# Second layer's attention: PSUM banks moved from the dense sums to the transposed weights

### What is the reference?

```python
def cross_attention(qm, mk, mv):
    s = jnp.einsum('nqhd,nmhd->nhqm', q, mk).astype(jnp.float32) * (MEM_HEAD_DIM ** -0.5)
    p = jax.nn.softmax(s, axis=-1).astype(mv.dtype)
    o = jnp.einsum('nhqm,nmhd->nqhd', p, mv)

def band_attention(q, kk, vv, sinks, key_valid):
    s = jnp.einsum('nqkgd,njkd->nkgqj', qg, kk).astype(jnp.float32) * (HEAD_DIM ** -0.5)
    ...
    e = jnp.exp(s - m)
    p = e / (jnp.sum(e, axis=-1, keepdims=True) + jnp.exp(sink - m))
    o = jnp.einsum('nkgqj,njkd->nqkgd', p.astype(vv.dtype), vv)

# layer 1
q, k, v, qm = attn_project(hp, attn_w_in[j])
a = swa_prompt(q, k, v, attn_sinks[j])
op = jnp.concatenate([a, cross_attention(qm, mk, mv)], axis=-1) @ attn_w_out[j]
xp = xp + op
xp = xp + swiglu(rmsnorm(xp, norm_ffn[i]), w_gate[i], w_up[i], w_down[i])
```

### What was edited?

Every unit's transposed weights now take their bank from a pool "T", as the others do from theirs, and the code that writes and reads them looks the bank up instead of naming bank 3. In the first layer that pool is bank 3 alone, as before. From the second layer's key projection to the end of its first output projection pass it is banks 2 and 3 in turn, and pool "G" (dense sums and weighted values) is banks 0 and 1 instead of 0, 1 and 2. After that the pools are as before.

```diff
-        self.pools = {"G": [0, 1, 2, 3, 4, 5], "S": [4, 6], "N": [6, 7]}
+        self.pools = {"G": [0, 1, 2, 3, 4, 5], "S": [4, 6], "N": [6, 7], "T": [3]}
...
         if q is not None:
-            self.take(("T", q), 3)
+            self.take(("T", q), "T")
         if v is not None:
             self.take(("PV", v), "G")
...
     p.use("c", [("awin", k) for k in range(4)])
     p.run(len(p.pending))
-    p.pools["G"] = [0, 1, 2]
+    p.pools["G"], p.pools["T"] = [0, 1], [2, 3]
     p.step("caches")
...
     pass1(1, T1)
     ws = [("wo2", 1, k) for k in range(6)]
     p.use("b", ws)
-    p.pools["G"], p.pools["N"] = [0, 1], [2]
+    p.pools["G"], p.pools["N"], p.pools["T"] = [0, 1], [2], [3]
...
-    turnb = banks[3].bitcast(BF16)
+    halfs = [b.bitcast(BF16) for b in banks]
...
             def turn(n):
-                u = units[n]
+                u, turnb = units[n], halfs[p.bank["T", n]]
...
             def turned(n):
-                u, PT = units[n], PTr[n % 2]
+                u, PT, turnb = units[n], PTr[n % 2], halfs[p.bank["T", n]]
```

More of the change, by code:

```diff
@@ L92, in __init__ @@
         self.core = core
-        self.steps, self.weights, self.bank, self.before, self.holder, self.turn = [], [], {}, {}, {}, {"G": 0, "S": 0, "N": 0}
-        self.pools = {"G": [0, 1, 2, 3, 4, 5], "S": [4, 6], "N": [6, 7]}
+        self.steps, self.weights, self.bank, self.before, self.holder, self.turn = [], [], {}, {}, {}, {"G": 0, "S": 0, "N": 0, "T": 0}
+        self.pools = {"G": [0, 1, 2, 3, 4, 5], "S": [4, 6], "N": [6, 7], "T": [3]}
         self.first, self.ends, self.units, self.norms = {}, {}, [], {}
```

### What does the profiler show before the change?

How to read it: one execution, slowest core, us unless ns; L and a number is a source line. 1 busy time by engine, 2 the same in 40 slices (tenths; PEclk the granted TensorE clock), 3 DMA queues, 4 the chain that set the end, 5 groups by cost and what they waited for, 6 DMA issues and landing times.

```text
span 2932.9 us, 48896 instructions; the slowest of 8 cores (2898.2 to 2932.9 us)
## 1 busy us (share of the span) xinstructions
PE 2827.0 (96%) x18810; PEld 1776.5 (61%) x18810; DVE 951.1 (32%) x2000; ACT 487.1 (17%) x1380; POOL 403.6 (14%) x723
## 2 busy tenths in 40 slices
PE   4999999999999999999989898999999999999997
PEld 1556666666666666666656554566666666666664
DVE  1424434441312213122171567554131221312116
ACT  2213202200010000000032554320000000000014
POOL 0012201000000100001001766300001000000100
PEclk8999999999999999999999999999999999999999
DMA  8464547244174451634214522623416354162513
GB/s 197 84 105 80 101 62 136 44 84 90 32 152 70 93 90 24 114 57 93 45 22 89 92 46 41 128 51 73 73 30 115 58 87 73 30 115 44 101 29 123
DMA packets 80856, 232.40 MB, mean 79 GB/s; under 512 B 11680, under 2 KB 26592, under 8 KB 80608
## 3 DMA queue, kind: packets, MB, share of 16 engines
q0 software_dynamic: 60624, 204.79, 40.2%
q1 hardware_dynamic: 20000, 24.41, 2.9%
HBM read 424.80 MB, written 11.11 MB: 149 GB/s over the span
## 4 chain that ended last, share of the span: by engine, by line
PE 93%; DVE 2%; DMA 1%; issue 1%; ACT 1%; SPq 1%; DVEq 0%; POOL 0%; ACTq 0%; POOLq 0%
PE bank L683 89%; DMA sbe_rx<-xe 1%; PE bank L816 1%; ACT sbe_rc L886 1%; DVE sbe_rx L1066 1%; DVE bank L1091 0%; PE bank L703 0%; SPq L1378 0%; ACT sbe_rn L886 0%; PE bank L753 0%; PE bank L748 0%; SPq L1385 0%; DVE sbe_ra L1069 0%; PE bank L783 0%; PE bank L712 0%
## 5 line engine op out<-in xcount | busy, mean ns | idle before, releaser
L683 PE MATMUL bank<-sbe_ra,sbe_rs 128*128 128x364 bf16 (+2 forms) x5840 | 972.0, 318 | 9.5 <-ACT sbe_ra L886 6.6
L683 PE MATMUL bank<-sbe_rb,sbe_rs 128*128 128x364 bf16 (+1 forms) x4608 | 779.1, 319 | 6.5 <-DVE sbe_rb L1069 6.5
L683 PEld LDWEIGHTS bank<-sbe_ra,sbe_rs 128*128 128x128 bf16 x5840 | 569.7, 98 | 342.1 <-issue 23.1
L683 PEld LDWEIGHTS bank<-sbe_rb,sbe_rs 128*128 128x128 bf16 x4608 | 450.4, 98 | 268.4 <-issue 15.4
L1066 DVE TENSOR_TENSOR sbe_rx<-sbe_rx,bank 128x364 f32<-128x364 f32 (+1 forms) x768 | 407.0, 531 | 423.9 <-PE bank L683 414.6
L886 ACT ACTIVATE sbe_rc<-bank 128x364 f32<-128x364 f32 (+5 forms) x332 | 154.1, 466 | 1858.3 <-PE bank L683 1858.3
L683 PE MATMUL bank<-sbe_rb,sbe_rc 128*128 128x364 bf16 (+2 forms) x2048 | 370.5, 318 | 0.0
L683 PE MATMUL bank<-sbe_ra,sbe_rc 128*128 128x364 bf16 (+2 forms) x1888 | 343.1, 317 | 0.0
L1066 DVE TENSOR_TENSOR sbe_rb<-sbe_rc,bank 128x364 bf16<-128x364 f32 (+2 forms) x180 | 90.1, 506 | 576.5 <-PE bank L683 570.5
L683 PEld LDWEIGHTS bank<-sbe_rb,sbe_rc 128*128 128x128 bf16 x2048 | 200.2, 98 | 116.0 <-issue 0.2
L1066 DVE TENSOR_TENSOR sbe_ra<-sbe_rc,bank 128x364 bf16<-128x364 f32 x132 | 70.2, 532 | 578.5 <-PE bank L683 578.5
(11 more groups left out here) (141 smaller groups left out, 1276.9 us busy)
## 6 DMA issues: line engine op xcount, KB each, us to landing
sbe_rs<-w_down POOLq DMA_DIRECT2D x55, 512.0 KB, 6.1
sbe_rs<-w_gate POOLq DMA_DIRECT2D x46, 512.0 KB, 7.5
sbe_rs<-w_up POOLq DMA_DIRECT2D x41, 512.0 KB, 8.6
sbe_rs<-conv_w_in POOLq DMA_DIRECT2D x37, 512.0 KB, 8.8
sbe_rc<-w_gate POOLq DMA_DIRECT2D x28, 512.0 KB, 9.0
sbe_rc<-w_up POOLq DMA_DIRECT2D x28, 512.0 KB, 7.2
sbe_rc<-w_down POOLq DMA_DIRECT2D x22, 512.0 KB, 7.0
sbe_rs<-w_out_a POOLq DMA_DIRECT2D x32, 320.0 KB, 4.2
```

Of the source, the lines that this page charges most:

```text
L683: i = e.matmul(out, lhsT=lhs(k), rhs=rhs(k), start=k == 0, stop=k == n - 1)
```

### How long did it take before?

| | us |
|---|---|
| median of 3 runs | 2932.4 (2931.07 to 2934.71) |
| the profiled execution, time | 2934.64 |
| its span, slowest core (core 0) | 2932.9 |
| spans of the even cores | 2932.9, 2927.0, 2928.5, 2929.3 |
| spans of the odd cores | 2900.2, 2898.2, 2904.4, 2899.5 |
| TensorE matmuls busy, core 0 | 2827.0 (96%) |
| VectorE busy, core 0 | 951.1 (32%) |
| ScalarE busy, core 0 | 487.1 (17%) |
| GpSimd busy, core 0 | 403.6 (14%) |
| chain that ended last, share of TensorE | 93% |

### What was expected?

The prediction took TensorE to bound the kernel where the change acts. Output projection loss 13 us, less 4 us won in back-to-back pairs, plus 1 us lost in the query projection, gave 10 us slower: 2942 us, between 2932 and 2955.

### What happened to the run time?

Run time stayed within half a per cent, up by 0.48%.

The changed kernel takes 2946.7 us (2944.68 to 2947.52, 4 runs) against 2932.6 us for the one before: a ratio of 1.0048, 95% interval 1.0035 to 1.0061, so 14.1 us slower. In the profiled executions the even cores have spans of 2941.5 to 2944.2 us (2927.0 to 2932.9 before) and the odd ones 2924.1 to 2926.1 us (2898.2 to 2904.4 before); the even cores still set the time. In some executions of any of these kernels the cores of one die show a lower granted clock and the time is some per cent longer; the ratios, intervals and ranges of executions here are of the others alone.

A forecast was written before the change was run, and what follows sets the result against it.

The forecast's parts named there:

- The output projection, forecast at 13 us lost: Output projection: with two banks, weighted values and dense groups wait for ScalarE's late copies; 1.1 us per repeat, about 12 repeats.
- The query projection, forecast at 1 us lost and 4 us won: Query projection: transposes hide under VectorE's work, 0.3 us in about 12 back-to-back pairs; 2.6 us dense groups mostly cover copies.
- The strongest way to the other side: Late copies move ahead, loss near 0.3 us per repeat, back-to-back pairs win 0.8 us each: 2927 us; chance of faster 0.11.

### Why was the prediction right, and where its terms were off?

The prediction said 2942 us, between 2932 and 2955, slower, because TensorE would wait for late copies of weighted values; the kernel took 2946.7 us, 14.1 us more than before.

**The main cause is shown.** The change leaves dense sums and weighted values two PSUM banks, and a bank with weighted values is emptied only after ScalarE has taken the exponentials of the same attention step. TensorE comes back to that bank sooner than it is free: in the output projection its waits for these copies grew from 4.7 to 18.7 us. With the banks as changed, but the copy moved ahead of the exponentials, the kernel took 2920.6 us, 26 us less than the changed kernel, and the waits for these copies all but vanished (0.6 us in the whole attention). The same move in the kernel before was worth only 7.0 us, so most of the 26 us belong to the two banks. With the third bank merely left unused and one transpose bank the kernel took 2948.5 us against 2931.9 us before, so the loss belongs to the lost bank and not to the alternation of the transposes.

**The output projection, forecast at 13 us lost: right, with two errors that offset each other.** The prediction followed one repeat of two attention steps and three dense groups and found 1.1 us lost in each of about 12. The repeat went from 7.57 to 8.87 us, 1.3 us, and there were ten of them (ten waits of a dense group and ten of weighted values); the stage went from 101.4 to 114.5 us on the mean of two cores. The mechanism was the one named: the second step's weighted values wait for the first step's copy, then the second dense group waits for the second step's copy. The Trainium skill, page "Perfetto Trace Analysis", section "Matmuls", says that independent matmul groups should rotate through different PSUM banks, so that emptying one overlaps the next group's matmuls. The trace agrees, and adds the number that matters here: a dense group of 10 matmuls lasts about 1.6 us, and the copy of the weighted values ends some 3 us after the matmuls that made them, so two banks do not cover it.

**The query projection, forecast at 1 us lost and 4 us won: the wait won was the one forecast, the wait lost was far larger, and the sign was wrong.** The prediction let the transposes run while VectorE was still busy, 0.3 us won in each of about 12 pairs of attention steps that stand back to back, and took a dense group of 2.6 us to be long enough for the copies. With the changed banks in the query projection and the stages before it alone, the kernel took 2935.8 us, 4.0 us slower than before (0.9 to 7.0 by the interval). TensorE's waits for VectorE in this stage fell from 13.4 to 9.2 us, the 4 us forecast, though the kernel before had nine of them and not 12. But waits for ScalarE's copies rose from nothing to 5.7 us, where 1 us was forecast. That is the term that was mis-sized: behind two attention steps in a row, the first one's copy is late for the dense group right behind the second. In one such pair, at full clock, a wait of 1.71 us at the transposes became one of 1.26 us at the weighted values, which need the same VectorE work, and one of 0.84 us at the dense group; the stretch from the second step's scores to that dense group went from 2.98 to 3.46 us.

With the third bank left unused and one transpose bank, the waits for ScalarE in this stage were only 2.0 and 2.4 us on two cores: TensorE, held up at the transposes, came to the bank later. So of the 3.9 us of waits for VectorE that the second transpose bank took away, 3.5 us came back as waits for ScalarE. The stage took 144.3 us with one transpose bank and 142.4 us with two, but most of these 1.9 us is TensorE's busy time (127.2 against 125.8 us for the same matmuls, at a mean granted clock of 0.96 against 0.98). Likewise, of the 4.2 us by which this stage grew when the third bank was left unused (140.1 to 144.3 us), 1.9 us are waits and 1.9 us busy time. Whether the banks or chance decided the clock is not shown.

**The strongest way to the other side, forecast as a loss of only 0.3 us per repeat if the copies move ahead as TensorE falls back: did not come.** A copy's time is set from within its own attention step, by scores, maxima and exponentials; when TensorE starts a step later, the copy is as much later. In the repeat of the changed kernel the first step's copy ends 4.25 us after that step's scores (1781.48 less 1777.23), and in the kernel before it was also 4.25 us (1780.48 less 1776.23).

**The sum.** The prediction's 13 less 4 plus 1 gave 10 us. Measured by stages, 12.5 us for the third bank in the output projection and 4.2 us in the query projection, less 1.9 us with the second transpose bank, give 14.8 us; the medians say 14.1 us. Of the output stage's 13 us the waits give 11.3 (18.6 less 7.3); the rest stands in TensorE's busy time, 93.8 and 94.3 us before and 95.8 and 96.0 us after for the same 732 matmuls, and why is open.

**What more is known, and what stays open.** With the copy early, two and two banks took 2920.6 us and three and one took 2924.8 us. The executions of the two do not overlap (five between 2918.7 and 2921.8 us, eight between 2924.1 and 2926.7 us), and the stages point the same way (253.9 and 250.7 us against 257.8 and 256.4 us): once the copy is early, the same change of banks is a small gain. In the output projection, where the clock hardly differed, 2.5 us of it stand (93.9 and 93.8 against 97.0 and 95.6 us), and the waits there fell from 2.6 to 0.4 us. Why the granted clock falls in some places of the query projection and not in others, and what the odd cores lost besides waits (they grew by 20 to 27 us but end before the even ones), was not settled.

### What carries over to other kernels?

How many PSUM banks this pool needed was set by the slowest to be emptied of those that share it: weighted values were held for some 3 us, until the exponentials ahead of their copy in ScalarE's queue were through, while TensorE wanted the bank again after a dense group of 1.6 us. Before taking a bank away, follow one repeat of the schedule and write down when each bank is free and when it is wanted again; and look first at what stands ahead of the copy in its engine's queue, because putting the copies ahead of the exponentials was worth 7.0 us with three banks and 26 us with two, while taking the third bank away cost 14.1 us and, once the copies came early, gained 4.2 us. A second buffer helps only as far as what follows does not run into the next wait: in the query projection it removed 4.2 us of waits for VectorE, and with the bank taken away for it 5.7 us of waits for ScalarE appeared. And compare durations from two traces only where the granted clock is the same: one pair of attention steps looked 0.11 us shorter after the change, and was 0.48 us longer at equal clock.

### What did the runs show of the hardware?

In the output projection TensorE's granted clock did not fall with its longer waits. The windows of core 0 from 1765 to 1865 us: busy us and instructions of PE, PEld, DVE, ACT and POOL, then the granted clock, DMA share and GB/s, before

```profile
1765.00:1865.00 100.00, 92.63 (x718) 51.55 (x716) 71.27 (x198) 41.01 (x206) 64.78 (x112) 0.99 0.44 79
```

and after

```profile
1765.00:1865.00 100.00, 81.37 (x641) 43.24 (x641) 66.47 (x180) 39.28 (x198) 60.58 (x105) 1.00 0.37 66
```

TensorE was idle 18.6 us of 100 instead of 7.4, in pieces of about 1 us, and stayed at the upper level of 2.4 GHz. The loss of this stage is not the clock's.

In the query projection the clock does fall, in every kernel measured here, and not in the same places. In one execution of the kernel before, TensorE waited the same 1.71 us ahead of the same transposes on two cores. On core 0 the clock then stood at the lower level of 1.2 GHz (0.50 from 1713 to 1716 us), the 8 transposes took 0.97 us and the 16 matmuls of the dense group 3.61 us; on core 4 it stayed at 2.4 GHz (1.00 from 1709 to 1712 us), and they took 0.61 and 2.64 us. In the changed kernel with the early copy the query projection lasted 139.2 us on core 0 at a mean granted clock of 0.96 and 136.1 us on core 4 at 0.99; TensorE's busy time for the same 1089 matmuls was 126.6 and 123.4 us, which is the whole difference. Differences of 1 to 3 us between two kernels in this stage can therefore come from the clock alone.
